# Stick-breaking suffix sums: later key blocks added up on VectorE, one ones-matmul per key block on TensorE

## What was changed

After the softplus, VectorE writes per head a second tile `sb_rest`: for block 2 a copy of its first 128 columns and the sum of its other 128 columns with block 3; for block 1 a copy of the first 128 columns and the sum of its other 256 columns with what was made for block 2. TensorE multiplies the triangular matrix by each of the four blocks as before, and the ones matrix by three operands (384, 256 and 128 columns) instead of six. The signal to TensorE, `sp_done`, moves from the softplus to the last of the additions.

```diff
+        g.SR = over("sb_rest", (P, 2, 640), F32, 82)
...
                 dve.wait_ge(s.ln_done, 4 * m + h + 1)
-                v.scalar_tensor_tensor(out=sp, in0=g.ZS[:, h % 2, :], scalar=0.0, in1=sp, op0=ALU.max, op1=ALU.add)\
+                sr = g.SR[:, h % 2, :]
+                link(v.scalar_tensor_tensor(out=sp, in0=g.ZS[:, h % 2, :], scalar=0.0, in1=sp, op0=ALU.max,
+                                            op1=ALU.add))
+                v.tensor_copy(sr[:, 384:512], sp[:, SB_OFF[2]:SB_OFF[2] + P])
+                link(v.tensor_tensor(sr[:, 512:640], sp[:, SB_OFF[2] + P:SB_OFF[2] + 2 * P],
+                                     sp[:, SB_OFF[3]:SB_OFF[3] + P], ALU.add))
+                v.tensor_copy(sr[:, 0:128], sp[:, SB_OFF[1]:SB_OFF[1] + P])
+                v.tensor_tensor(sr[:, 128:384], sp[:, SB_OFF[1] + P:SB_OFF[1] + 3 * P], sr[:, 384:640], ALU.add)\
                     .then_inc(s.sp_done, 1)
...
                 pe.wait_ge(s.sp_done, 4 * m + h + 1)
+                sp, sr = g.SP[:, h % 2, :], g.SR[:, h % 2, :]
+                rest = (sr[:, 0:384], sr[:, 384:640], sp[:, SB_OFF[3]:SB_OFF[3] + P])
                 for c in range(NT):
-                    for c2 in range(c, NT):
-                        at = SB_OFF[c] + (c2 - c) * P
-                        ins = mm(flat[:, at:at + SB_LEN[c2]], g.mat[:, M_SUFFIX, :] if c2 == c else ones,
-                                 g.SP[:, h % 2, SB_OFF[c2]:SB_OFF[c2] + SB_LEN[c2]], start=c2 == c,
-                                 stop=c2 == NT - 1, skip_group_check=True)
+                    at, end = SB_OFF[c], SB_OFF[c] + SB_LEN[c]
+                    ins = mm(flat[:, at:end], g.mat[:, M_SUFFIX, :], sp[:, at:end], start=True, stop=c == NT - 1,
+                             skip_group_check=True)
+                    if c < NT - 1:
+                        ins = mm(flat[:, at + P:end], ones, rest[c], start=False, stop=True, skip_group_check=True)
                 ins.then_inc(s.suf_done, 1)
```

## The program it belongs to

```python
def stick_breaking_attention(q, k, v):      # 4 heads of 64, 512 tokens, two layers
    for t0 in range(0, S, SB_BLOCK):
        ...
        z = jnp.einsum('bhqd,bhkd->bhqk', qb, kp) * scale
        mask = jnp.arange(t1)[None, :] < jnp.arange(t0, t1)[:, None]
        log_skip = jnp.where(mask, jax.nn.log_sigmoid(-z), 0.0)
        later = lax.cumsum(log_skip, axis=3, reverse=True) - log_skip
        att = jnp.where(mask, jnp.exp(jax.nn.log_sigmoid(z) + later), 0.0)
        outs.append(jnp.einsum('bhqk,bhkd->bhqd', att, vp))
```

## Baseline

| | |
|---|---|
| time, median of 3 runs | 3675.08 us (3674.18 to 3675.76) |
| the profiled execution: its own time, and its span | 3671.33 us, 3669.3 us |
| mean granted TensorE clock | 0.981 of full speed |
| TensorE busy | 3487.7 us, 95% of the span |
| VectorE busy | 1727.0 us, 47% |
| ScalarE busy | 1303.6 us, 36% |
| GpSimd busy | 1253.6 us, 34% |

### Its profile

One profiled execution on the slowest core, in us unless ns is written; L12 is line 12 of the kernel. 1 busy time (PEld: TensorE's weight loads), 2 busy tenths in 40 slices (PEclk: granted clock), 3 DMA queues, 4 the chain that ended last, 5 costly groups with the idle time before them and its releaser, 6 DMA issues.

```text
span 3669.3 us, 43216 instructions
## 1 busy us (share of the span) xinstructions
PE 3487.7 (95%) x15924; PEld 2821.4 (77%) x15924; DVE 1727.0 (47%) x2346; ACT 1303.6 (36%) x1850; POOL 1253.6 (34%) x526
## 2 busy tenths in 40 slices
PE   8999998999999999999899999889998999999898
PEld 7888776778886788877687888658787877877577
DVE  3322456463314533145656331563686387345733
ACT  3222345442224422233544222453343244444343
POOL 4444322044443344432204444333322322342122
PEclk9999999999999999999999999989999999999999
DMA  4222211022222222221102222312211211231111
GB/s 153 97 97 95 74 66 41 4 98 93 97 98 80 81 97 92 97 81 64 52 1 86 97 93 97 105 63 81 71 62 46 81 63 53 81 106 61 46 52 58
DMA packets 76648, 280.97 MB, mean 77 GB/s; under 512 B 8512, under 2 KB 8640, under 8 KB 76128
## 3 DMA queue, kind: packets, MB, share of 16 engines
q1 hardware_dynamic: 75600, 274.66, 21.6%
q10 hardware_dynamic: 912, 4.39, 0.3%
HBM read 276.92 MB, written 2.10 MB: 76 GB/s over the span
## 4 chain that ended last, share of the span: by engine, by line
PE 86%; DVE 9%; issue 2%; ACT 2%; POOL 0%; ACTq 0%; DVEq 0%; POOLq 0%
PE ps L1408 15%; PE ps L1410 15%; PE ps L1409 15%; PE ps L1451 3%; PE ps L1453 3%; PE ps L1452 3%; PE ps L1875 3%; PE ps L1477 2%; PE ps L1475 2%; PE ps L1476 2%; PE ps L1861 2%; PE ps L1917 1%; PE ps L1801 1%; PE ps L1651 1%; PE ps L1803 1%
## 5 line engine op out<-in xcount | busy, mean ns | idle before, releaser
L428 POOL TENSOR_TENSOR w_lo<-raw,w_hi 128x1024 fp32r<-128x1024 f32 x514 | 1241.9, 2419 | 2392.2 <-ACT w_hi L478 2391.8
L1408 PE MATMUL ps<-x_hi,w_hi 128*128 128x512 f32 x2624 | 1075.5, 410 | 4.7 <-issue 4.6
L1410 PE MATMUL ps<-x_hi,w_lo 128*128 128x512 f32 x2624 | 1025.9, 391 | 0.0
L1409 PE MATMUL ps<-x_lo,w_hi 128*128 128x512 f32 x2624 | 1025.4, 391 | 0.0
L478 ACT ACTIVATE w_hi<-raw 128x1024 fp32r<-128x1024 f32 x514 | 541.5, 1056 | 1125.9 <-PE ps L1410 593.3
L1408 PEld LDWEIGHTS ps<-x_hi,w_hi 128*128 128x128 f32 x2624 | 495.1, 189 | 128.5 <-issue 29.3
L1409 PEld LDWEIGHTS ps<-x_lo,w_hi 128*128 128x128 f32 x2624 | 494.9, 189 | 120.9 <-issue 22.5
L1410 PEld LDWEIGHTS ps<-x_hi,w_lo 128*128 128x128 f32 x2624 | 493.8, 188 | 104.6
L944 DVE TENSOR_TENSOR T<-T,ps 128x512 f32<-128x512 f32 x88 | 60.5, 688 | 567.7 <-PE ps L1410 557.9
L949 DVE TENSOR_TENSOR h_lo<-T,h_hi 128x512 f32 x88 | 236.9, 2693 | 10.8
L535 ACT ACTIVATE T<-ps 128x512 f32<-128x512 f32 x88 | 52.6, 598 | 360.1 <-PE ps L1410 354.6
(11 more groups left out here) (302 smaller groups left out, 5010.7 us busy)
## 6 DMA issues: line engine op xcount, KB each, us to landing
raw<-in_weights SPq DMA_DIRECT2D x514, 512.0 KB, 3.2
Y<-in_x_t SPq DMA_DIRECT2D x1, 2048.0 KB, 7.9
mem<-in_mem_t ACTq DMA_DIRECT2D x2, 1024.0 KB, 6.6
out_t<-Y SPq DMA_DIRECT2D x8, 256.0 KB, 2.2
ple_p<-in_p_t ACTq DMA_DIRECT2D x2, 512.0 KB, 4.8
mat<-in_mats SPq DMA_DIRECT2D x1, 768.0 KB, 11.4
masks<-in_masks ACTq DMA_DIRECT2D x1, 576.0 KB, 8.4
rope<-in_rope_b ACTq DMA_DIRECT2D x1, 512.0 KB, 6.6
```

The source lines that it names most:

```text
L428: pool.tensor_tensor(g.wl[:, k, :], g.raw[:, k, :], g.wh[:, k, :], ALU.subtract).then_inc(s.lo_ready, 1)
L1408: mm(out, wh[:, c], xh[:, kc, :], start=kc == 0, stop=False)
L1409: mm(out, wh[:, c], xl[:, kc, :], start=False, stop=False)
L1410: ins = mm(out, wl[:, c], xh[:, kc, :], start=False, stop=kc == DC - 1)
```

## On the chip

The edit hardly moved the run time (+0.43%).

The changed kernel takes 3689.28 us (median of 6 runs, 3688.67 to 3691.63) against 3674.41 us for the kernel before in the same rounds: ratio 1.0043, 95% interval 1.003 to 1.0056, so it is slower by 11 to 21 us, 14.9 us by the medians. The predicted time was 3683.5 us, with a range up to 3688.5.

What follows compares the result with a forecast made beforehand. TensorE, 95% busy, was taken to bound the kernel. Plus 2.35 us four times, plus 0.2 twice and minus 0.35 twice made about plus 9 us, taken as 8.4: 3683.5 us, range 3674 to 3688.5.

Steps and rivals of the forecast that it cites:

- TensorE saves 0.85 us a head by its columns: Suffix sums of each head: 2048 columns instead of 2560 save a fifth of 4.25 us, 6.8 us in all.
- 1.1 us by the count of instructions: Suffix sums of each head: the saving if time goes by instructions, 14 instead of 20, rather than by columns.
- VectorE's chain takes about 1.05 us, and six heads already wait for VectorE: Copies, additions and linked wait before the signal take about 1.05 us; in six of eight heads added VectorE time lands on the path.
- In the second and third heads the chain's tail is caught behind GpSimd, plus 3.2 us: Second and third head of each layer: chain ready near 478.5 instead of 475.3, behind GpSimd's next subtraction of 2.36 us.
- a softplus pass that stood still until GpSimd was done: Second head before the change: softplus issued at 472.82 ended 1.35 us after GpSimd's subtraction ended at 473.93.
- In the fourth heads minus 0.35 us: Fourth head of each layer: TensorE starts about 0.5 us late and saves 0.85, so minus 0.35, twice.
- The sum, about plus 9 us: All eight heads together: the kernel slower by about 9 us, of which the prediction took 8.4.
- plus 3.2, less 0.85: 2.35 us, four times: Second and third heads of both layers: later signal less TensorE's saving, 9.4 us in all.

## Looking back

### Why the prediction was right in direction and too low

The kernel became slower, as forecast, but by 14.9 us and not by 8.4, and beyond the range. The change concerns eight heads, four in each of two layers. Below, the wait of a head is the time from TensorE's last weight load of the projection tile ahead to its first load for the suffix sums, and the break is the time from there to the first load of the next tile.

**The main cause is one short VectorE copy per head that is caught behind a GpSimd subtraction in the second and third head of each layer (2.34 us instead of 0.23): it makes TensorE wait 4.65 us instead of 1.48, and the wait lowers TensorE's clock to half, so that the shortened sums then take 5.84 to 6.22 us instead of 3.45.** With GpSimd held back until VectorE is done and TensorE kept busy in the wait, the changed kernel took 3675.4 us, the same as the kernel before (ratio 1.0003, 0.9994 to 1.0012). With GpSimd held back alone it took 3680.8 us.

- **TensorE saves 0.85 us a head by its columns.** Right. At full clock the break fell from 4.33 to 3.45 us, 0.88. With the seven matmuls alone, and VectorE's additions left out, the kernel took 3666.8 us against 3675.0: the saving reaches the end. The prediction's other figure, 1.1 us by the count of instructions, is a slip: six of twenty instructions in 4.25 us are 1.3 us.
- **VectorE's chain takes about 1.05 us, and six heads already wait for VectorE.** Right. Where GpSimd stays away the wait grew by 1.05 to 1.10 us (first heads, 0.76 to 0.81 before, 1.86 after), which takes back more than the 0.88 saved.
- **In the second and third heads the chain's tail is caught behind GpSimd, plus 3.2 us.** Right: 4.65 less 1.48 is 3.17. The prediction read this from a softplus pass that stood still until GpSimd was done. The Trainium skill says the same in "SBUF — State Buffer", section "Who interferes with whom": of a VectorE and a GpSimd instruction that need the port pair which the two share, the one that issues first keeps it for its whole length, and the other fully blocks. The trace agrees: the copy that started 0.08 us behind a GpSimd subtraction of 2.34 us took 2.34 us itself.
- **In the fourth heads minus 0.35 us.** Nearly right: the wait grew by 0.56 and the break fell by 0.99, minus 0.43.
- **The sum, about plus 9 us.** This step failed, in its term "plus 3.2, less 0.85: 2.35 us, four times". It priced the matmuls after the longer wait at full clock, and gave the clock no term. The granted clock falls to 0.50 at the end of the wait, and the break is 1.5 to 1.9 us longer than before the change instead of 0.88 shorter: 10.4 us over the four heads. The eight heads lose 19.1 us, and without these 10.4 they would lose 8.7, close to the sum of the prediction. With the wait filled by four spare matmuls, and the copy caught as before, these breaks were 3.45 us at a clock of 1.00; so it is the standing still that lowers the clock, not what the other engines do. The Trainium skill has a page on this, "TensorE: Matmul & The Clock Gate", section "HAM oscillation — how this bites in real kernels": in a kernel whose groups of matmuls are parted by waits for DMA, the clock comes down in each of these waits. The trace agrees, with 0.50 at the start of the sums after each of four waits of 4.65 us. In the run with the wait filled the heads lost 10.4 us less, but the kernel took 3685.9 us, only 3.4 less than the changed kernel: outside the heads its trace is 8.1 us longer.

The heads' 19.1 us and the medians' 14.9 differ by 4 us. The two traces themselves are 17.3 us apart (spans of 3669.3 and 3686.6 us), since that of the kernel before is of an execution 3 us below the median. With the whole 19.1 on top of the 3675 that the forecast started from, the time would have been 3694 us and further beyond the range. Outside the heads (span less the heads' time) the traces of all runs lie between 3624.7 and 3632.8 us, with stretches of granted clock 0.50 at the statistics between the layers in three of the seven, where the way from the one layer's last head to the next layer's first takes 4 to 5 us longer. The one trace of the kernel before has none there, and neither has either of the changed kernel, so these stretches do not explain the 4 us as far as the traces go; their cause stays open.

### What to carry to other kernels

Work moved from TensorE to an engine that TensorE already waits for is paid at full price, and only what TensorE saves counts against it: here 0.88 us saved against 1.05 us of chain. Before short SBUF copies are put on such a path, look in the timeline for the next GpSimd instruction behind them: here a copy of 0.23 us cost GpSimd's whole 2.34 us. And price what follows a lengthened TensorE wait at half clock as well as at full, since the matmuls behind the wait can lose nearly as much as the wait itself: here 2.4 to 2.8 us, behind a wait that had grown by 3.17.

### What the runs showed of the hardware that was not expected

A wait of 1.48 us left TensorE's granted clock at 1.00 in the kernel before, and one of 1.86 us in the first heads of the changed kernel. One of 2.55 us, with GpSimd held back, lowered it in two of four heads (0.72 over the window of the sums, breaks of 5.14 and 5.15 us instead of 3.45), and one of 4.65 us lowered it in all eight that were profiled with nothing put into the wait. With two matmuls put into the wait of 2.55 us the clock stayed at 1.00 in all four heads of the execution that was profiled. So the same wait costs a different time from head to head and from layer to layer, and one trace of it is not a price.
